# Moving the merge of the two mixer branches from VectorE to GpSimd, behind another order of its products

## The edit

GpSimd no longer multiplies `sgb` by `sg` ahead of VectorE's read. VectorE reads the value tile times `sg` as soon as the sigmoid is there, and GpSimd then makes two operations of each block: `mrg = yb * sgb`, and `mrg = mrg + ya`. VectorE's own addition into `mrg` goes. ScalarE's next sigmoid waits for VectorE's read of `yb` rather than for GpSimd's product.

```diff
@@ gpsimd
         for f in range(KD):
-            pool.wait_ge(*evac_count(T_GLU + 4 * (f // 2) + f % 2))
+            pool.wait_ge(*evac_count(T_GLU + 4 * (f // 2) + 2 + f % 2))
+            if f >= 2:
+                pool.wait_ge(S["m_ready"], f - 1)
             if f == 4 or f == 6:
                 mod_piece(26 + f // 2)
-            g.tensor_tensor(sgb[:, f, :], sgb[:, f, :], sg[:, f % 2, :], ALU.mult).then_inc(S["mul_done"], 1)
+            g.tensor_tensor(mrg[:, f % 2, :], yb[:, f % 2, :], sgb[:, f, :], ALU.mult).then_inc(S["mul_done"], 1)
+            pool.wait_ge(S["mul_done"], f + 1)
+            g.tensor_tensor(mrg[:, f % 2, :], mrg[:, f % 2, :], ya[:, f, :], ALU.add).then_inc(S["mrg_ready"], 1)
         mod_piece(30)
         mod_piece(31)
@@ scalar
                 if q:
-                    act.wait_ge(S["mul_done"], 2 * q + f - 1)
+                    act.wait_ge(*evac_count(T_GLU + 4 * q - 2 + f))
@@ vector
-                dve.wait_ge(S["mul_done"], 2 * qq + f + 1)
+                dve.wait_ge(S["evac_act"], evac_count(tile - 2)[1])
+                if qq:
+                    dve.wait_ge(S["mul_done"], 2 * qq + f - 1)
                 b = V_BGLU + 2 * qq + f
-                stt(yb[:, f, :], tile_bank(tile), vecT[:, b:b + 1], sgb[:, 2 * qq + f, :], AD, M).then_inc(S["evac_dve"], 1)
-            for f in range(2):
-                dve.wait_ge(*evac_count(T_GLU + 4 * qq + 2 + f))
-                tt(mrg[:, f, :], yb[:, f, :], ya[:, 2 * qq + f, :], AD).then_inc(S["mrg_ready"], 1)
+                stt(yb[:, f, :], tile_bank(tile), vecT[:, b:b + 1], sg[:, f, :], AD, M).then_inc(S["evac_dve"], 1)
             lo(G0 + 6 + 2 * qq)
```

## What the kernel has to compute

```python
glu_v, glu_g = jnp.split(s @ lp['w_glu'] + lp['b_glu'], 2, axis=-1)
y_b = glu_v * jax.nn.sigmoid(glu_g)
merged = jax.nn.sigmoid(gate_a) * y_a + jax.nn.sigmoid(gate_b) * y_b
return merged @ lp['w_o'], states
```

## The kernel as it stood

| | |
|---|---|
| median of 3 runs | 588.46 us (586.49 to 590.2) |
| the profiled execution's own time, and its span | 590.2 us, 588.0 us |
| TensorE (PE) busy | 557.1 us, 95% |
| VectorE (DVE) busy | 357.2 us, 61% |
| ScalarE (ACT) busy | 209.3 us, 36% |
| GpSimd (POOL) busy | 44.3 us, 8% |

### Its profile

One profiled execution on the slowest core, in us unless ns is written; L12 is line 12 of the kernel. 1 busy time (PEld: TensorE's weight loads), 2 busy tenths in 40 slices (PEclk: granted clock), 3 DMA queues, 4 the chain that ended last, 5 costly groups with the idle time before them and its releaser, 6 DMA issues.

```text
span 588.0 us, 8821 instructions
## 1 busy us (share of the span) xinstructions
PE 557.1 (95%) x3502; PEld 451.8 (77%) x3502; DVE 357.2 (61%) x563; ACT 209.3 (36%) x328; POOL 44.3 (8%) x60
## 2 busy tenths in 40 slices
PE   5895999999999999998999989989999999999996
PEld 1223886566565677446999989879999999999996
DVE  5896684456554479995016797577545545454634
ACT  6616142202121110421066763355333444443323
POOL 0001111100000000115010550000000000000000
PEclk9898999979999999998999999989999999999998
DMA  8769876702229743225136993607465555556201
GB/s 307 307 203 371 323 233 212 219 19 71 72 82 98 107 117 98 72 71 167 48 106 217 330 294 130 215 1 261 169 214 156 201 179 178 169 188 205 80 0 71
DMA packets 65578, 96.46 MB, mean 164 GB/s; under 512 B 2304, under 2 KB 54288, under 8 KB 65296
## 3 DMA queue, kind: packets, MB, share of 16 engines
q1 hardware_dynamic: 60368, 78.84, 44.0%
q0 software_dynamic: 4608, 16.78, 8.1%
q10 hardware_dynamic: 576, 0.49, 0.5%
HBM read 94.56 MB, written 1.54 MB: 163 GB/s over the span
## 4 chain that ended last, share of the span: by engine, by line
PE 87%; DMA 4%; DVE 4%; ACT 2%; issue 1%; SPq 1%; DVEq 0%; ACTq 0%
PE bank L1144 24%; PE bank L1222 14%; PE bank L1224 14%; PE bank L1223 14%; PE bank L1122 5%; DMA raw<-in_w_in 3%; PE bank L1167 2%; PE bank L1088 2%; PE bank L1075 2%; DMA xtok<-in_ctx 2%; PE bank L1154 1%; PE bank L1211 1%; DVE w_lo L626 1%; PE bank L1209 1%; PE bank L1210 1%
## 5 line engine op out<-in xcount | busy, mean ns | idle before, releaser
L626 DVE TENSOR_TENSOR w_lo<-raw,w_hi 128x1024 fp32r<-128x1024 f32 x92 | 108.8, 1220 | 86.8 <-ACT w_hi L508 86.8
L1144 PE MATMUL bank<-hT,raw 128*128 128x256 f32 x288 | 127.5, 611 | 0.0
L1222 PE MATMUL bank<-h_hi,w_hi 128*128 128x256 f32 x432 | 123.3, 285 | 2.8 <-DVE h_lo L629 2.8
L1224 PE MATMUL bank<-h_hi,w_lo 128*128 128x256 f32 x432 | 122.9, 285 | 0.0
L1223 PE MATMUL bank<-h_lo,w_hi 128*128 128x256 f32 x432 | 122.9, 284 | 0.0
L508 ACT CAST w_hi<-raw 128x1024 fp32r<-128x1024 f32 x92 | 94.5, 1047 | 63.5 <-PE bank L1224 61.7
L1144 PEld LDWEIGHTS bank<-hT,raw 128*128 128x128 f32 x288 | 59.1, 209 | 58.9 <-issue 57.7
L1222 PEld LDWEIGHTS bank<-h_hi,w_hi 128*128 128x128 f32 x432 | 83.7, 194 | 3.4 <-DVE h_lo L629 3.2
L1223 PEld LDWEIGHTS bank<-h_lo,w_hi 128*128 128x128 f32 x432 | 83.6, 194 | 0.0
L1224 PEld LDWEIGHTS bank<-h_hi,w_lo 128*128 128x128 f32 x432 | 83.6, 194 | 0.0
L1222 PE MATMUL bank<-a_hi,w_hi 128*128 128x256 f32 x176 | 50.1, 285 | 0.0
(11 more groups left out here) (186 smaller groups left out, 784.6 us busy)
## 6 DMA issues: line engine op xcount, KB each, us to landing
raw<-in_w_ff_in SPq DMA_DIRECT2D x22, 1024.0 KB, 5.1
raw<-in_w_in SPq DMA_DIRECT2D x16, 1024.0 KB, 6.5
piece<-in_w_mod POOLq DMA_DIRECT2D x32, 512.0 KB, 5.9
raw<-in_w_ff_out SPq DMA_DIRECT2D x11, 1024.0 KB, 4.8
piece<-in_w_mod SPq DMA_DIRECT2D x16, 512.0 KB, 5.4
raw<-in_w_glu SPq DMA_DIRECT2D x8, 512.0 KB, 4.0
raw<-in_w_o SPq DMA_DIRECT2D x4, 1024.0 KB, 8.1
xtok<-in_x SPq DMA_DIRECT2D x2, 1024.0 KB, 7.9
```

The lines of the kernel that those rows point to most:

```text
L626: return v.tensor_tensor(o, a, b, op)
L1144: last = mm(o, wv[:, k, f * P:(f + 1) * P], rhs[:, k], start=k == 0, stop=k == k_n - 1)
L1222: mm(o, wh, xh, start=first, stop=False, skip_group_check=True)
L1224: return mm(o, wl, xh, start=False, stop=final, skip_group_check=True)
```

## A guess before measuring

TensorE was taken to bound the kernel nearly everywhere; laps of about 7.1 us would delay the last `yb` some 2.5 us, raising its wait from 2.41 to about 5 us, giving 591.0 us, between 587.0 and 596.0.

## On the chip

Change in run time: +0.52%.

| | before | after |
|---|---|---|
| median of 13 runs each | 588.13 us | 591.27 us |
| ratio after to before, 95% interval | | 1.0052 [1.0034, 1.0069] |
| span of the profiled execution | 588.0 us | 588.2 us |
| TensorE / VectorE / ScalarE / GpSimd busy, us | 557.1 / 357.2 / 209.3 / 44.3 | 555.7 / 358.7 / 209.6 / 53.9 |

The kernel became 3.1 us slower. The two profiled spans are nearly equal only because the stages ahead of the change ran 1.8 us earlier in the one execution than in the other: the first `yb` starts at 328.48 us instead of 330.31 us. From the first `yb` to the end of the span it is 259.7 us after and 257.7 us before, 2.0 us more. (Over all eight traces of this case the first `yb` starts between 327.43 and 330.31 us, though no edit touches what stands ahead of the stage; so the laps are compared within each trace.)

The account below looks back on a forecast made before the run.

Parts of the forecast that it names:

- TensorE pays for the laps only once, in the wait ahead of `w_o`: GLU stage: TensorE idles once, 2.41 us ahead of the `w_o` product, until VectorE's last value-tile read; forecast about 5 us.
- The gain can be at most the 2.41 us of that wait: GLU laps: removing 0.74 us of `mrg` additions from VectorE per lap could save at most TensorE's whole 2.41 us wait.
- A ring: GLU laps: VectorE's next `yb` waits for four GpSimd operations, `m_hi` and `m_lo`; about 7.1 us a lap, previously 6.61.
- The step behind it: Within a lap: VectorE busy about 4.2 us after first `yb`, GpSimd finishing some two and a half operations, others 0.74 us each.
- The first lap loses more than the others: First GLU lap, 6.1 us before the change, was expected to lose more time than the later laps.
- The DMA issue in the third lap adds 0.6 us: Third GLU lap: the DMA issue inside it was expected to add 0.6 us of GpSimd's time.
- The last `yb` comes 2.5 us later: End of the GLU laps: VectorE's last `yb`, and with it TensorE's start on `w_o`, some 2.5 us later.
- The rest of the merge hides behind the first products with `w_o`: After the last `yb`: remaining merge work was expected to hide behind the first 72 products with `w_o`.
- The rival: GLU laps: GpSimd at 2 us an operation, DMA issues delaying VectorE; 9 us a lap, 597 us; over 1% slower, chance 0.21.
- the late DMA: Ahead of `x1T`: GpSimd's later DMA issues holding VectorE up, part of the 597 us case; no separate size given.

## Afterwards

### Why the prediction was right

The prediction was 591.0 us, within 1%, a little slower; measured were 591.27 us and +0.5%. The direction and the main path, VectorE's last `yb` and with it TensorE's wait, were right. That the total came within 0.3 us is in part luck: 2.5 us were to come from the laps, which gave 2.07 us, and about 1 us that the traces don't show made up the rest.

**The main cause.** VectorE was rid of 0.74 us of additions a lap, and the change put four GpSimd operations in place of two into each lap, all of them in the chain from one `yb` over `mrg`, `m_hi` and `m_lo` to the next `yb`. GpSimd's operations that read the SBUF and VectorE's operations with two SBUF operands wait for each other: VectorE's pair of `w_lo` went from 2.35 to 3.28 us (2.90 us in the third lap), GpSimd's operations from 0.74 us to as much as 1.72 us. The longer `w_lo` by itself takes back what was saved. The rest is the chain: VectorE waits for it for 0.19, 0.19 and 1.05 us, where it had no gap before. Three laps took 21.38 instead of 19.31 us, and TensorE's wait ahead of `w_o` grew by the same 2.07 us.

Taking either part away took the loss away. With GpSimd only writing a constant in each of its operations, and reading nothing, the laps took 17.11 us and the `w_lo` pair of the first lap 2.35 us (one run, 585.59 us beside 588.11 us of the kernel before); the chain was shorter there too, as such an operation takes 0.31 us. With only the addition moved, so that two of GpSimd's four operations stand outside the chain, the laps took 20.08 us, and the kernel was not measurably slower than before (ratio 0.9982 [0.9955, 1.0009]). With all four operations on GpSimd, but four `mrg` buffers and VectorE's `m_lo` behind the next lap's `yb`, so that one pair of `m_lo` falls behind the last `yb`, it was not measurably slower either (ratio 0.9998 [0.9976, 1.0020]).

The Trainium skill, page "SBUF — State Buffer", section "Who interferes with whom", says that a VectorE instruction with two SBUF inputs contends with a GpSimd instruction that reads the SBUF, but not with one that only writes it, and that the second to start is blocked until the first is done. The runs agree: 3.28 us for the `w_lo` pair beside reading operations, 2.35 us beside writing ones; an addition of GpSimd that started 1.00 us ahead of the end of a `w_lo` took 1.60 us; and `yb`, which takes one operand from the PSUM, stays at 0.47 to 0.48 us in all the traces.

Point by point:

- *TensorE pays for the laps only once, in the wait ahead of `w_o`.* Right: after the change too it waits nowhere else in this stage. The wait was expected at about 5 us and is 4.48 us.
- *The gain can be at most the 2.41 us of that wait, from 0.74 us of additions a lap.* Too generous as a bound: with the additions left out on every engine, the laps lost 0.79 us in all and the wait 0.79 us. In the second lap VectorE then waited 0.70 us for ScalarE's rounding of the weights, and its accumulation took 2.63 us beside two GpSimd operations.
- *A ring (`yb`, four GpSimd operations, `m_hi`, `m_lo`, the next `yb`) of about 7.1 us a lap.* Right in length, 7.13 us on average (6.61, 7.16, 7.61). The step behind it failed: it kept VectorE busy for 4.2 us after the first `yb`, with its operations no longer than before, let only GpSimd be slowed, and left the rest of the lap as waiting. Its 1.5 us for the accumulation is even below the 1.76 us of the row that it was read from. In the second lap VectorE is busy for 5.3 us after its first `yb` (0.4 + 3.2 + 1.7), GpSimd's operations there take 1.60 to 1.72 us but for the first, and VectorE hardly waits (0.19 us). In the first two laps the forecast time that was to be waiting was mostly longer work; only in the third, with the DMA issue, did VectorE wait for long (1.05 us). Opening the ring, by four buffers and a later `m_lo`, showed this: the second and third lap kept 7.02 and 7.36 us, without a gap.
- *The first lap loses more than the others.* Wrong: it lost 0.52 us, the second 0.55 us and the third 1.00 us.
- *The DMA issue in the third lap adds 0.6 us.* Right: with it moved out of the chain the lap fell by 0.49 us, from 7.61 to 7.12 us.
- *The last `yb` comes 2.5 us later.* 2.07 us.
- *The rest of the merge hides behind the first products with `w_o`.* Right: no later wait of TensorE in the two traces differs, and the time from TensorE's start on `w_o` to the end of the span is 237.2 us before and 237.1 us after.
- *The rival, 2 us for each GpSimd operation and 9 us a lap, 597 us.* No operation took more than 1.72 us, no lap more than 7.61 us, and the late DMA held VectorE up for only 0.70 us ahead of `x1T`.

The traces account for 2.0 us of the 3.1 us; the 95% interval of the loss is 2.0 to 4.1 us. Within the span the loss is rather 3.5 us, as the kernel before spends 0.4 us more of its time outside its span. The mean granted clock of the timed runs was 0.972 after the change, and 0.975 in the runs of the kernel before that were taken beside the experiments; so the rest may be more time at the low clock behind the longer wait, but no run isolated it, and in the two profiled executions it was 0.976 after and 0.973 before. This part stays open.

### What to carry to other kernels

Work moved from VectorE to GpSimd is not off VectorE as long as both read the SBUF. Here a GpSimd operation of 0.74 us beside a VectorE operation with two SBUF operands lengthened that operation by up to 0.54 us; look in the profile for the same shape with two durations (1.22 and 1.76 us). Put such an operation where nothing behind it feeds the next turn of the engine that it relieves. Here the addition alone could move without a measurable loss; the reordered pair could not as it stood, but could with two more buffers and `m_lo` taken later. None of the variants that compute the same result was clearly faster than the kernel before. A sum that comes out right can hide a step that is wrong: check whether the time is a wait or a longer operation.

### What the runs showed of the hardware

A one-operand VectorE operation isn't free of GpSimd either. The accumulation that multiplies by a scalar (128 x 1024) took 1.23 us beside GpSimd's reading operations. With GpSimd only writing constants it took 0.75 us; no GpSimd operation ran beside it there.

TensorE's clock behind the wait ahead of `w_o` had two outcomes. TensorE's busy time (instructions), granted clock, DMA share and GB/s in stretches of 2 us: the changed kernel, then the changed kernel with the DMA issue moved out of the chain, then the kernel before with the additions left out.

```profile
350.00:352.00 2.00, 0.91 (x7) 0.94 0.21 61
352.00:354.00 2.00, 2.00 (x11) 0.50 0.83 252
354.00:356.00 2.00, 2.00 (x14) 0.70 0.62 184
```

```profile
350.00:352.00 2.00, 0.57 (x2) 0.58 1.07 374
352.00:354.00 2.00, 2.00 (x11) 0.50 0.98 326
354.00:356.00 2.00, 2.00 (x11) 0.50 0.51 161
356.00:358.00 2.00, 2.00 (x15) 0.71 0.92 293
```

```profile
346.00:348.00 2.00, 0.82 (x7) 1.00 1.03 349
348.00:350.00 2.00, 2.00 (x19) 1.00 0.96 370
```

Behind the idle time ahead of `w_o`, where it lasted 2.41 to 4.48 us (five traces), the clock fell to 0.50, the lower of its two levels (1.2 of 2.4 GHz), and in 2 us TensorE then did 11 or 12 of its instructions instead of 19; where it lasted 0.55 to 1.62 us (three traces), the clock stayed at 1.00. How long the low level lasted did not follow the wait: longest behind 3.97 us, shorter behind 4.48 us. From TensorE's start on `w_o` to the end of the span it was 237.2 us before, 237.1 us after the change, 238.2 us with the DMA issue moved, and 236.2 us without additions: a shorter wait can give back up to about a microsecond more than itself. With GpSimd only writing it was 236.7 us.
